# Dots dealt out between split stages, sums in two halves, and another order for tile 0's front

### What is the reference?

```python
xn = rmsnorm(xp, g_mix_norm[l])
q_lat, q_rope, ckv, kr, z, z_b = project(xn, pos_p, w_in[l], ...)
o_lat = prompt_attention(q_lat, q_rope, ckv, kr)
y_conv = short_conv(z_ext, conv_w[l])
xp = xp + mix_out(o_lat, y_conv, z_b, ...)     # group norms of both halves, then @ w_o
xp = xp + peer_prompt(rmsnorm(xp, g_ffn_norm[l]), ...)
...
def peer_block(x, w_query, sub_keys, expert_u, expert_v):
    q = (x @ w_query).reshape(t, PEER_HEADS, 2, PEER_DK // 2)
    s = jnp.einsum('thcd,ckd->thck', q, sub_keys)
    sv, si = lax.top_k(s, PEER_TOPK)
    cand = ...                                   # 16 x 16 sums of two keys
    top_s, pos = lax.top_k(cand, PEER_TOPK)
    experts = jnp.take_along_axis(cidx, pos, axis=-1)
    g = jax.nn.softmax(top_s, axis=-1)
    u = expert_u[experts]                        # gathered rows
    v = expert_v[experts]
    a = jax.nn.gelu(jnp.einsum('td,thkd->thk', x, u))
    return jnp.einsum('thk,thkd->td', g * a, v)
```

### Which lines change?

Tile 0's front: the latent columns of the input projection come first and the convolution's later; the four heads run as one batch (`first_heads`); the convolution's half of the group norm is made inside that stage, and its half of the output projection runs before the attention half (`first_mix`); the queries start from rows not yet scaled by the norm, and the scale is put in when the key scores are copied (`first_ffn`, `scale_first_xn2`); the first selection takes one head, the second another, then two and four. `xn2_cur` is placed by four transfers and no longer by VectorE. `table_ready` is a one-column activation that has a function's table loaded early.

In all tiles: stages that wait for ScalarE in the middle are split in two (`norm` and `scale`, `latent_norm` and `latent_scale`, `head` and `probs`, `mix_norm` and `mix_scale`, `ffn_norm` and `ffn_scale`). VectorE's four dots of the next group are dealt out in `shares` between the stages. TensorE runs half of the group's stages, half of its sums, the other stages, the other sums. ScalarE's Gelu of the next group always comes after the stages. For pages the dots and sums, split before too, follow the new rule. The diff, cut:

```diff
+IN_COLS = [(0, 256), (256, 256), (512, 192)] + [(704 + 256 * k, 256) for k in range(4)] + [(1728 + 256 * k, 256) for k in range(2)]
+LATENT, Z_IN, Z_GATE, CONV = 0, 3, 5, 7
...
 def parts_of(u):
 
-    return [(0, 2), (2, 4), (4, 8)] if u == 0 else [(0, 4), (4, 8)]
+    return [(0, 1), (1, 2), (2, 4), (4, 8)] if u == 0 else [(0, 4), (4, 8)]
...
 def project_stages(u):
 
     n = len(UNITS[u])
-    return ([(name, i) for i in range(n) for name in ("norm", "turn")] + [("z_in", k) for k in range(2)] + [("z_gate", k) for k in range(2)]
-            + [("latent", k) for k in range(3)] + [("conv", 0), ("latent_norm", 0), ("conv", 1)] + [("kv_rows", i) for i in range(n)])
+    return ([(name, i) for i in range(n) for name in ("norm", "scale", "turn")] + [("latent", k) for k in range(3)] + [("z_in", 0), ("latent_norm", 0), ("z_in", 1)]
+            + [("z_gate", k) for k in range(2)] + [("conv", 0), ("latent_scale", 0), ("conv", 1)] + [("kv_rows", i) for i in range(n)])
 
 
 def mix_stages(u):
 
+    if u == 0:
+        return [(name, 0) for name in ("q_proj", "q_latent", "first_heads", "attn", "first_mix", "first_ffn", "ffn_turn")]
     stages = []
     for i in range(len(UNITS[u])):
         stages += [("q_proj", i), ("q_latent", i)]
-        stages += [("pages", n) for n in range(SB * QUARTERS + QUARTERS)] if u == SAMPLE else [("head", (i, h)) for h in range(H + 1)]
-        stages += [("attn", i), ("mix_norm", i)]
-    return stages + [("mix_out", k) for k in range(N_OUT)] + [(name, i) for i in range(len(UNITS[u])) for name in ("ffn_norm", "ffn_turn")]
+        stages += [("pages", n) for n in range(SB * QUARTERS + QUARTERS)] if u == SAMPLE else [(name, (i, h)) for h in range(H + 1) for name in ("head", "probs")][:-1]
+        stages += [("attn", i), ("mix_norm", i), ("mix_scale", i)]
+    return stages + [("mix_out", k) for k in range(N_OUT)] + [(name, i) for i in range(len(UNITS[u])) for name in ("ffn_norm", "ffn_scale", "ffn_turn")]
...
-START_SLOTS, START_PIECES = 6, N_IN + N_OUT + 3
+START_SLOTS, START_PIECES = 6, N_IN + N_OUT + 2
...
+def shares(n, k):
+
+    cuts = [(n * i + k) // (k + 1) for i in range(k + 2)]
+    return list(zip(cuts[:-1], cuts[1:]))
...
+
+            def first_heads():
+
+                pe.wait_ge(on.qlat_kept, 1)
+                pe.wait_ge(on.q_roped, 1)
+                for h in range(H):
+                    dst = F[0][:, h * P:(h + 1) * P]
+                    for c in range(2):
+                        nc.tensor.matmul(dst, q_lat[:, c, h, :], ckvT[:, c, 0:P], start=(c == 0), stop=False)
+                    last = nc.tensor.matmul(dst, q_ro[:, h, :], krT[:, 0:P], start=False, stop=True)
+                last.then_inc(on.scores_made, H)
+                pe.wait_ge(on.held_squared, 1)
+                nc.tensor.matmul(F[1][:, :], ones[:], W[3][:, 0:512], start=True, stop=True).then_inc(on.held_summed, 1)
+                pe.wait_ge(on.probs_made, H)
+                for h in range(H):
+                    last = nc.tensor.transpose(F[2][:, h * P:(h + 1) * P], W[0][:, h * P:(h + 1) * P], ident[:])
+                last.then_inc(on.probs_turned_a, H)
+                pe.wait_ge(on.probs_kept_a, H)
+                for c in range(2):
+                    for h in range(H):
+                        last = nc.tensor.matmul(F[3 + c][:, h * P:(h + 1) * P], ckv_rows[:, 0, c * P:(c + 1) * P], W[1][:, h * P:(h + 1) * P],
+                                                start=True, stop=True)
+                last.then_inc(on.pv_made, H)
+
+            def first_mix():
+
+                pe.wait_ge(on.mix_squared, 1)
+                nc.tensor.matmul(F[0][:, :], ones[:], W[0][:, 0:512], start=True, stop=True).then_inc(on.mix_summed, 1)
+                pieces = [weights(0, N_IN + j) for j in range(N_OUT)]
+                pe.wait_ge(on.held_normed, 1)
+                for j in range(N_OUT):
+                    for k in range(4, DC):
+                        nc.tensor.matmul(F[1 + j][:, 0:256], W[2][:, k * P:(k + 1) * P], pieces[j][:, k, :], start=(k == 4), stop=False)
+                pe.wait_ge(on.mix_normed, 1)
+                for j in range(N_OUT):
+                    for k in range(4):
+                        last = nc.tensor.matmul(F[1 + j][:, 0:256], W[2][:, k * P:(k + 1) * P], pieces[j][:, k, :], start=False, stop=(k == 3))
+                    last.then_inc(on.w_used, 1)
...
             def tile(it):
 
                 for g, stages in enumerate(PLAN[it]):
-                    ahead = 1 if has_pages(stages) else len(stages)
+                    ahead = (len(stages) + 1) // 2
                     for s in stages[:ahead]:
                         stage(*s)
-                    v_group(it, g)
+                    v_group(it, g, 0, G // 2)
                     for s in stages[ahead:]:
                         stage(*s)
+                    v_group(it, g, G // 2, G)
...
+            def first_heads(own):
+
+                act.wait_ge(on.max_made, H)
+                for h in range(H):
+                    keys = W[0][:, h * P:(h + 1) * P]
+                    last = nc.scalar.activation(keys, keys, ACT.Exp, bias=small_col(C_GM + h), scale=SCALE, accum_out=small_col(C_PL + h))
+                last.then_inc(on.exp_made, H)
+                act.wait_ge(on.held_ms, 1)
+                rsqrt_start(own, W[3][:, 0:512], W[3][:, 512:1024]).then_inc(on.held_rs, 1)
+                act.wait_ge(on.pv_made, H)
+                for c in range(2):
+                    last = nc.scalar.copy(o_lat[:, c * 512:(c + 1) * 512], F[3 + c][:, :])
+                last.then_inc(on.olat_kept, H)
+
+            def place_xn2():
+
+                act.wait_ge(on.xn2_scaled, 1)
+                for i in range(2):
+                    for j in range(2):
+                        act.dma_start(xn2_cur[i * HB:(i + 1) * HB, j, :], xn2_next[j * HB:(j + 1) * HB, :]).then_inc(on.xn2_placed, 16)
+
...
             def tile(it):
                 for g, stages in enumerate(PLAN[it]):
-                    late = has_pages(stages)
-                    if g and not late and g + 1 < GROUPS:
-                        gelu_group(it, g + 1)
-                    if g == GROUPS - 2 and not late and it < LAST:
-                        load_xn2(it + 1)
                     if g:
                         diag_group(it, g)
                     for s in stages:
                         stage(own, *s)
-                    if g and late and g + 1 < GROUPS:
+                    if g and g + 1 < GROUPS:
                         gelu_group(it, g + 1)
-                    if g == GROUPS - 2 and late and it < LAST:
+                    if g == GROUPS - 2 and it < LAST:
                         load_xn2(it + 1)
                     if g == X1_GROUP:
                         load_x1(it)
 
             own = Own(act, on.act_own, 0)
             act.wait_ge(on.consts_ready, 9 * 16)
...
+            def first_heads(own):
+
+                of_head = [P, H, P]
+                probs = split(W[0][:, 0:512], H)
+                dve.wait_ge(on.scores_made, H)
+                v.scalar_tensor_tensor(out=probs, in0=low_keys[:, 0:P].unsqueeze(1).to_broadcast(of_head), scalar=q_limit[:, 0:1],
+                                       in1=split(F[0][:, :], H), op0=ALU.add, op1=ALU.min).then_inc(on.scores_masked, H)
+                dve.wait_ge(on.scores_masked, H)
+                own(v.tensor_reduce(small_col(C_PM, H), probs, AX.X, ALU.max))
+                v.tensor_scalar(small_col(C_GM, H), small_col(C_PM, H), -SCALE, None, ALU.mult).then_inc(on.max_made, H)
+                dve.wait_ge(on.held_summed, 1)
+                mean(W[3][:, 512:1024], F[1][:, :], P).then_inc(on.held_ms, 1)
+                dve.wait_ge(on.exp_made, H)
+                own(v.reciprocal(small_col(C_PLS, H), small_col(C_PL, H)))
+                v.tensor_tensor(probs, probs, small_col(C_PLS, H).unsqueeze(2).to_broadcast(of_head), ALU.mult).then_inc(on.probs_made, H)
+                dve.wait_ge(on.probs_turned_a, H)
+                v.tensor_copy(W[1][:, 0:512], F[2][:, :]).then_inc(on.probs_kept_a, H)
+                dve.wait_ge(on.held_ms, 1)
+                dve.wait_ge(on.held_rs, 1)
+                sharpen(own, W[3][:, 512:1024], W[3][:, 0:512], W[2][:, 0:512])
+                to = W[2][:, 512:1024]
+                own(v.tensor_tensor(to, mix_raw[:, 512:1024], W[3][:, 0:512], ALU.mult))
+                v.tensor_tensor(split(to, 4), split(to, 4), spread_cols(ROW_GOUT + 4, 4, P), ALU.mult).then_inc(on.held_normed, 1)
+
+            def first_mix(own):
+
+                to = W[2][:, 0:512]
+                dve.wait_ge(on.held_normed, 1)
+                dve.wait_ge(on.mix_summed, 1)
+                mean(W[0][:, 0:512], F[0][:, :], P).then_inc(on.mix_ms, 1)
+                dve.wait_ge(on.mix_ms, 1)
+                dve.wait_ge(on.mix_rs, 1)
+                sharpen(own, W[0][:, 0:512], W[1][:, 0:512], to)
```

(156 more changed lines are left out.)

22 lines of the change are left out of this document (8 added, 14 removed).

### What did one profiled run look like?

One profiled execution on the slowest core, in us unless ns is written; L12 is line 12 of the kernel. 1 busy time (PEld: TensorE's weight loads), 2 busy tenths in 40 slices (PEclk: granted clock), 3 DMA queues, 4 the chain that ended last, 5 costly groups with the idle time before them and its releaser, 6 DMA issues.

```text
span 3777.0 us, 38663 instructions
## 1 busy us (share of the span) xinstructions
PE 2582.5 (68%) x11488; PEld 1425.9 (38%) x11488; DVE 2270.7 (60%) x5446; ACT 799.9 (21%) x2035; POOL 2302.3 (61%) x2068
## 2 busy tenths in 40 slices
PE   7447765778754876776546888665576787867764
PEld 6425443444431533343223444442243333322331
DVE  2574575555787465657875556568844454544683
ACT  1111311232112122321112133211111221221111
POOL 0254654556544677767775666666665776757675
PEclk9778877889876988998777899887777887877767
DMA  5488997978977999999998988999999999999998
GB/s 220 146 311 335 358 342 274 358 266 326 364 279 244 381 402 332 345 397 410 370 366 303 401 319 280 367 363 362 369 356 351 366 361 353 365 314 371 411 380 322
DMA packets 368615, 1278.40 MB, mean 338 GB/s; under 512 B 59308, under 2 KB 77910, under 8 KB 353048
## 3 DMA queue, kind: packets, MB, share of 16 engines
q0 software_dynamic: 297216, 1082.26, 76.6%
q1 hardware_dynamic: 62324, 168.67, 11.8%
q10 hardware_dynamic: 8868, 25.00, 2.0%
HBM read 1262.31 MB, written 13.48 MB: 338 GB/s over the span
## 4 chain that ended last, share of the span: by engine, by line
DVE 38%; PE 25%; issue 14%; DMA 8%; another core or an unknown queue 6%; ACT 5%; POOL 3%; SPq 0%; DVEq 0%; ACTq 0%; POOLq 0%
DVE u_ring L1563 16%; PE acc L873 8%; PE front L572 5%; DMA u_ring<-in_expert_u,pick_cur 4%; PE front L751 3%; DVE si_u L1440 3%; DVE sv L1439 2%; DVE work L1440 2%; DVE work L1439 2%; PE front L698 1%; ACT diag L1125 1%; POOL u_ring L1680 1%; POOL v_ring L1680 1%; DMA v_ring<-in_expert_v,pick_cur 1%
## 5 line engine op out<-in xcount | busy, mean ns | idle before, releaser
L1680 POOL DMA_INDIRECT v_ring<-in_expert_v,pick_cur x1024 | 1165.5, 1138 | 805.1 <-PE acc L873 486.9
L873 PE MATMUL acc<-v_ring,diag 128*64 128x512 f32 x4096 | 1200.0, 726 | 644.8 <-ACT diag L1125 509.2
L1680 POOL DMA_INDIRECT u_ring<-in_expert_u,pick_cur x1024 | 1120.6, 1094 | 636.3 <-issue 302.3
L1563 DVE CUSTOM_DVE_ANT_0 u_ring<-u_ring,xn_cur 128x1024 f32<-128x1024 f32 x1024 | 1207.6, 1223 | 282.5 <-DMA u_ring<-in_expert_u,pick_cur 212.5
L873 PEld LDWEIGHTS acc<-v_ring,diag 128*64 128x64 f32 x4096 | 355.1, 166 | 1362.1 <-issue 794.8
L1118 ACT ACTIVATE gelu<-dots 128x4 f32<-128x4 f32 x256 | 52.7, 206 | 1747.5 <-DVE dots L1563 1520.3
L572 PE MATMUL front<-work,w_ring 128*128 128x256 f32 (+4 forms) x1520 | 314.3, 349 | 39.0 <-DMA w_ring<-in_w_pieces 16.1
L572 PE MATMUL front<-mo,w_ring 128*128 128x256 f32 (+4 forms) x1520 | 305.8, 341 | 17.3 <-issue 17.3
L1125 ACT ACTIVATE diag<-ident,wgt 128x64 f32<-128x64 f32 x1024 | 269.3, 334 | 127.6 <-DVE wgt L1569 63.2
L572 PEld LDWEIGHTS front<-work,w_ring 128*128 128x128 f32 (+1 forms) x1520 | 256.5, 207 | 95.6 <-issue 45.5
L572 PEld LDWEIGHTS front<-mo,w_ring 128*128 128x128 f32 (+1 forms) x1520 | 257.1, 205 | 40.4 <-issue 18.0
(11 more groups left out here) (257 smaller groups left out, 2379.1 us busy)
## 6 DMA issues: line engine op xcount, KB each, us to landing
w_ring<-in_w_pieces SPq DMA_DIRECT2D x110, 1024.0 KB
u_ring<-in_expert_u,pick_cur POOLq DMA_INDIRECT x1024
v_ring<-in_expert_v,pick_cur POOLq DMA_INDIRECT x1024
v_ring<-in_w_pieces SPq DMA_DIRECT2D x10, 1024.0 KB, 11.2
x_t<-in_x_prompt SPq DMA_DIRECT2D x16, 512.0 KB
work<-in_cache_ckv SPq DMA_DIRECT2D x64, 128.0 KB
xn_cur<-scratch ACTq DMA_DIRECT2D x14, 512.0 KB
w_ring<-in_w_pieces SPq DMA_DIRECT2D x6, 768.0 KB
```

Source lines behind the costliest of these rows:

```text
L873: last = nc.tensor.matmul(acc[rows, half, :], diag[:, s % RING, :], v_ring[:, s % RING, half * 512:half * 512 + 512], start=(s < 2), stop= ...
L1563: v.tensor_tensor_reduce(u_ring[:, slot, :], u_ring[:, slot, :], xn2_cur[:, block_of(r), :], 1.0, 0.0, ALU.mult, ALU.add, dots[:, g * G + ...
L1680: pool.indirect_dma_start(ring[:, slot, :], None, a[table][0], bass.IndirectOffsetOnAxis(ap=pick, axis=0)).then_inc(loaded[slot], 16)
```

### How fast was the old version?

| | us |
|---|---|
| median of 3 runs | 3777.38 |
| lowest to highest | 3767.34 to 3777.7 |
| the profiled execution | 3778.84 |
| its span in the trace | 3777.0 |

### What was predicted before the run?

The prediction took the order in which engines hand over groups of four gathers as the bound, no one engine. 3777 less 26 (front) and 75 (steady part) gave 3676 us, between 3575 and 3765.

### Did it help?

Slower: a run takes 0.67% more time than it did.

| | median us | runs | lowest to highest |
|---|---|---|---|
| before | 3780.54 | 29 | 3759.16 to 3814.27 |
| changed | 3809.47 | 29 | 3781.4 to 3835.78 |

The ratio is 1.0067, 95% interval 1.0045 to 1.0089: slower by 0.67%. The medians lie 29 us apart. Each ratio in this document sets a kernel beside runs of the kernel before made with it, and leaves out executions more than 1.5% above the fastest of their kernel, so it need not equal the ratio of the medians. The profiled execution of the changed kernel has a span of 3811.5 us.

A forecast was written before the change was run, and what follows sets the result against it.

The forecast's parts named there:

- The forecast's own way to a loss: Steady groups: later dots and Gelu delay next weights 0.5 us in each of 250 groups, 125 us; slower had chance 0.11.
- The front: Tile 0 before the first gather: batching, earlier projection and smaller norm and selection work save 26 us in sum.
- The batched heads: Tile 0's front: four heads, run one after the other from 68.3 to 85.5 us, take half when batched, 8 us less.
- The layer's output projection: Tile 0's front: half of its 16.78 us of matmuls runs ahead of the attention norm, 8 us less.
- 20 us less together: Tile 0's front: norm on half the columns, scaling off the first query's way, one head selected first: some 20 us.
- The give-back: After the first gather: the second head's selection only moves there, where VectorE is busy; about 10 us come back.
- The steady term: Gather groups: dots between split stages and earlier half sums save 75 us, a sixth of GpSimd's 457.8 us wait for TensorE.
- the sums in halves: Steady groups: the first half no longer waits for all stages, freeing half the ring earlier; unsized share of 75 us.
- the later rate of 367 GB/s: Stretch from 700 to 1200 us: raising its 308 GB/s to the rate near the end would save 80 us.

The follow-up runs named there:

- the fastest kernel: The changed kernel with each unit's two rope tables loaded ahead of its weight pieces, new loops kept: 3732.41 us, ratio to before 0.9886.

### Why was the prediction wrong?

It forecast 3676 us, faster by 101 us: 26 us from tile 0's front and 75 us from the steady part, the gather groups after it. The changed kernel took 3809.47 us against 3780.54 us. The main cause of the loss is a wait that the forecast put at nothing: VectorE stood 80.7 us for tables that the new order of stages needs earlier and that were still loaded late. Beside that, the 75 us were taken too large.

**Missed: rotary tables that land late.** The new column order moves the latent stages ahead of the gate's, and with them the moment when VectorE needs the rotary tables. The order of SyncE's loads was left as it was: the tables stand behind seven weight pieces, and the seventh waits for a ring slot that TensorE frees only one stage after VectorE's need. VectorE stood 80.7 us in five waits of 12.1 to 21.6 us, one in each unit of rows after the first; the kernel before had none. With the tables loaded ahead of the pieces, and nothing else changed, the kernel took 3732.41 us, ratio to before 0.9886 (0.9847 to 0.9925) instead of 1.0067: 77 us less by the medians, 68 us by the ratios. The same move in the kernel before gave 0.9974 (0.993 to 1.0018), no difference that can be told. So the lateness is shown to be the loss, and without it the change is a gain of 1.1%, some 43 us of the 101 forecast. The step that failed is that the forecast let the stages change places at no price: it read the diff of the compute engines and not SyncE's list, which the diff leaves alone.

The Trainium skill, page "Perfetto Trace Analysis", section "DMA Instruction — HWDGE (DVE, Sync)", has the sequencer that issues a DMA wait for its semaphores and come free for its next instruction only when that issue is done. The trace agrees for SyncE's list: in the longest case four weight issues, with the waits in them, took 42.17 us, and the tables' issues followed only then. The Trainium skill, page "DMA: Bandwidth & Descriptors", section "Queues, rings and completion order", says that each DMA engine takes a ring's descriptors in order. The trace fits it: `sin_t`, 0.88 us behind the issue of a weight piece, landed 6.96 us after its own. No run tests it, for in each of them some load was issued within 1.4 us ahead of `sin_t`.

**The forecast's own way to a loss.** The strongest way to a slower kernel was to be the later dots and Gelu, 125 us, for about 3801 us. That the time came out near this figure is chance. With the three loops that order dots, sums and Gelu put back as before, and the tables still late, the kernel took 3805.09 us (ratio 1.0065, 1.003 to 1.01), no better than the changed one: the loops were not the loss. In the kernel before they do cost something alone, 3796.75 us, 1.0056 (1.0026 to 1.0085): some 21 us and not 125.

**The front: right in sum, wrong in parts.** The forecast took 36 us off and gave 10 back. The first dot ends 33.6 us earlier (168.9 to 135.3 us). The scores start 3.8 us earlier, which was not in the forecast (68.31 to 64.48 us). The batched heads, taken as 8 us less, saved nothing: 17.2 us from the first scores to the attention's output projection, before (68.31 to 85.53) and after (64.48 to 81.72). In the batch the steps of all heads come one behind the other: scores to 70.70 us, then the softmax and the transposes to 77.16 us, then the sums over the values and their copies. The layer's output projection, half of whose matmuls now come earlier, fell from 16.78 to 7.19 us, 9.6 us less against the forecast's 8. From the start of the attention's projection to that of the layer's, the norm above all, it is 11.8 us instead of 18.9, and from the layer's output projection's end to the first dot's end 34.6 us instead of 47.7: 20 us less together, as taken. The give-back, 10 us in the forecast, was 15.5 us at slot 32 of tile 0, where 18.1 us of the lead were left. It need not be lost: with the tables loaded first the lead was 17.6 us at that slot and 35.1 us at the first dot of tile 1; with the old loops put back as well, 15.8 and 12.8 us (one execution each). What the front is worth at the end was not isolated. With the front and the split stages kept, the old loops put back and the tables loaded first, the kernel took 3764.54 us, 0.9968 (0.9923 to 1.0013).

**The steady term: 75 us was mis-sized, and its reading failed.** With the tables in time, the new loops, which deal out the dots, halve the sums and put the Gelu last, are worth 32 us (3764.54 to 3732.41 us; 3741.43 to 3791.76 against 3716.24 to 3749.82). They are so only beside the rest of the change (split stages, their new places, tile 0's front), for in the kernel before they lose; which part it takes was not tried. The forecast gave a share to the sums in halves, since GpSimd waited 457.8 us for TensorE. With the sums in one block again, the dots still dealt out and the tables first, the kernel took 3740.09 us, 0.9894 (0.9833 to 0.9954): that share cannot be told from nothing, though these few runs could hide some 30 us. GpSimd's wait for TensorE did fall to 102.1 us, but its wait for VectorE's dots rose from 158.2 to 558.5 us, and it stayed high in the fastest kernel too (468.2 us). GpSimd takes its list in order, so the wait moves from one name to the other: together the two were 616.0 us before, 660.6 us changed and 585.3 us in the fastest kernel. A sixth of one of them was no price. The forecast also had the stretch from 700 to 1200 us come up to the later rate of 367 GB/s. It did not: 308 GB/s before, 298 GB/s changed, 300 GB/s even in the fastest kernel.

### What carries over to other kernels?

When stages change places, go through every list that feeds them, the loads above all: ask of each input what its transfer is queued behind, and whether that can be issued before the stage that needs the input. Here two tables behind seven pieces in a ring of two slots were tied to the use of the fifth piece. And a wait that may only have changed its name, from one engine to another, is not yet a cause: put the old order back and time it before you believe it.

### What did the runs show that was not expected?

The same late tables cost 77 us with the new loops (80.7 us of waits; 3809.47 to 3732.41 us) and 41 us with the old ones, whose dots come ahead of the stages (72.4 us of waits; 3805.09 to 3764.54 us). By the ratios that is 68 and 37 us, and from their intervals I estimate the difference at 32 us, give or take 28: it is there, but its size is open. It is the other side of the 32 us that the new loops bring with the tables in time and do not bring without. That dots already done leave work for the other engines during the wait is a possible reason, and only argued.
